# Expert numbers earlier, a half mask, and an attention output product in three fp32r passes

## What was changed

The output product reads weights and rows as a high part (rounded to fp32r) and a low part (the rest), in three passes: high by high, low by high, high by low. GpSimd makes the parts of the weights and the low part of the rows; ScalarE makes the high part of the rows with a second copy. VectorE orders the experts and writes their numbers before it turns the first expert's rows. For the selected and window units the mask product covers only the columns of the diagonal block, behind the scores. The high parts of the weights take ring places, so parts 8 to 12 are loaded later; one more part of expert 0 is loaded before the numbers are needed (`AHEAD` 6), and places are dealt out in another order (`TURN_BACK`). Changes of counts that only follow from these are left out.

```diff
@@ -66,6 +66,8 @@
 N_QV = len(Q_MADE)
+OUT_PARTS = (*((kind, 0, q) for q in range(4) for kind in ("high", "low")), *(("rows", 0, q) for q in range(4)),
+             *((kind, 1, q) for q in range(4) for kind in ("high", "low")), *(("rows", 1, q) for q in range(4)))
 N_PLACE = ((6, 0), (6, 2), (0, 0), (0, 2), (1, 0), (1, 2), (6, 0))
@@ -100,12 +102,13 @@
 TURN_ROWS = {(0, 0): 1, (0, 3): 2, (2, 1): 3, (3, 1): 4, (4, 1): 5, (4, 3): 6, (5, 3): 7}
-AHEAD = 5
+AHEAD = 6
 SENT = (*STREAM[:16], *STREAM[32:32 + AHEAD], *STREAM[16:32], *STREAM[32 + AHEAD:])
...
 EARLY = {13: (8192, 3), 14: (14848, 3), 16: (9728, 4)}
-SENT_FIRST = (*range(13), 20, 13, 14, 16, 15, 17, 18, 19)
+TURN_BACK = {17: (1, 0), 22: (0, 42), 24: (0, 0), 38: (0, 0)}
+SENT_FIRST = (*range(8), 19, 13, 14, 16, 21, 8, 9, 10, 11, 12, 15, 17, 18, 20)
 assert 4 * sum(WIDE) == FFE and SPILL % (32 * SPILL_G) == 0
@@ -253,8 +256,7 @@
                 continue
-            if n == 32 + AHEAD:
-                home, end = 0, 0
+            home, end = TURN_BACK.get(n, (home, end))
             while end + size > LENGTHS[home]:
@@ -279,6 +281,7 @@
         w_hi = [over(f"w_hi{n}", [P, ITEM], at_arena + 4 * at) for n, at in enumerate((12288, 8192))]
+        a_xhi, a_xlo = over("a_xhi", [P, TB, KD, P], at_xs), f_xlo
         q_xhi = ring_lo[6][:, 2 * QUART:4 * QUART].rearrange("p (k t) -> p k t", k=KD)
...
@@ -510,6 +513,11 @@
             return ring[:, i, a], w_hi[(i + 1) % 2][:, a], ring_lo[i][:, a]
+
+        def a_quarter(c, q):
+
+            i, a = (I_OUT + c) % SLOTS, slice(QUART * q, QUART * q + QUART)
+            return ring[:, i, a], ring_lo[4 + c][:, a], ring_lo[i][:, a]

...
@@ -693,13 +701,13 @@
                     sp.wait_ge(heads_ok, 8)
-                if n == 15:
+                if n == 8:
                     sp.wait_ge(res_ps, 11)
-                if n == 18:
+                if n == 10:
                     sp.wait_ge(res_ps, 12)
+                if n == 19:
+                    sp.wait_ge(s_ps, UNITS)
                 if n == 20:
-                    sp.wait_ge(s_ps, UNITS)
-                if n == 21:
                     sp.wait_ge(lg_ps, 2)
@@ -780,6 +788,22 @@
                     inverse_rms(S_C, 1, DH, kc_ss, 1, kc_rs)
+            pool.wait_ge(q_ps, 4)
+            for n, (kind, c, q) in enumerate(OUT_PARTS):
+                if kind == "rows":
+                    pool.wait_ge(heads_ok, NG * c + q + 1)
+                    ks, ts = slice(2 * q, 2 * q + 2), slice(P * c, P * c + P)
+                    pool.tensor_tensor(a_xlo[:, ks, ts], xT[:, ks, ts], a_xhi[:, c, ks, :].bitcast(F32),
+                                       ALU.subtract).then_inc(out_parts, 1)
+                    continue
+                whole, high, low = a_quarter(c, q)
+                if kind == "high":
+                    i = I_OUT + c
+                    pool.wait_ge(slot_full[i % SLOTS], full(i))
+                    pool.tensor_copy(high, whole).then_inc(out_parts, 1)
+                else:
+                    pool.wait_ge(out_parts, n)
+                    pool.tensor_tensor(low, whole, high.bitcast(F32), ALU.subtract).then_inc(out_parts, 1)
             norm(3)
...
@@ -1144,6 +1168,8 @@
                 act.wait_ge(heads_ps, NG * tb + g + 1)
+                act.activation(a_xhi[:, tb, 2 * g:2 * g + 2, :],
+                               heads_bank(g).rearrange("p (k t) -> p k t", k=2), ACT.Copy)
                 act.activation(xT[:, 2 * g:2 * g + 2, P * tb:P * tb + P],
@@ -1798,15 +1824,19 @@
             step(dve.tensor_reduce(m_at, wide8, AX.X, ALU.add))
+            step(dve.tensor_tensor(m_Q, m_at.unsqueeze(2).broadcast_to(square),
+                                   cf[:, C_TBL + 3 * NE:C_TBL + 4 * NE].unsqueeze(1).broadcast_to(square), ALU.is_equal))
+            step(dve.tensor_tensor(wide8, m_Q.rearrange("p e q -> p q e"), numbers.unsqueeze(1).broadcast_to(square),
+                                   ALU.mult))
+            step(dve.tensor_reduce(m_order, wide8, AX.X, ALU.add))
+            dve.tensor_copy(m_exp[:, :], m_order).then_inc(route_ready, 1)
             dve.wait_ge(wr_in, 80)
...
                                   gain[:, G_ROWS:G_ROWS + KD].unsqueeze(2).broadcast_to([P, KD, 32]),
-                                  ALU.mult).then_inc(rows_ready, 1)
-            step(dve.tensor_tensor(m_Q, m_at.unsqueeze(2).broadcast_to(square),
-                                   cf[:, C_TBL + 3 * NE:C_TBL + 4 * NE].unsqueeze(1).broadcast_to(square), ALU.is_equal))
+                                  ALU.mult).then_inc(xt_ready, 1)
             tables = cf[:, C_TBL:C_TBL + 3 * NE].rearrange("p (n q) -> p n q", n=3)
@@ -1823,10 +1853,6 @@

-            step(dve.tensor_tensor(wide8, m_Q.rearrange("p e q -> p q e"), numbers.unsqueeze(1).broadcast_to(square),
-                                   ALU.mult))
-            step(dve.tensor_reduce(m_order, wide8, AX.X, ALU.add))
-            dve.tensor_copy(m_exp[:, :], m_order).then_inc(route_ready, 1)
             step(dve.tensor_tensor(m_key, m_all, m_tab[:, 1, :], ALU.subtract))
@@ -2354,12 +2380,13 @@
                            start=True, stop=False)
-                    if j % 2 == 0 and br is not None:
-                        mm(dst[:, j // 2, :], cb[:, 0:P], cb[:, P:3 * P].unsqueeze(1).broadcast_to([P, 2, 2 * P]),
-                           start=True, stop=False)
                     q = b_qT[0:DA, GRP * g + j, P * tb:P * tb + P]
                     k = b_kT[0:DA, 0:2, g, 0:P] if br is None else b_kT[0:DA, br, g, :]
-                    last = mm(dst[:, j // 2, 256 * (j % 2):256 * (j % 2) + 256], q, k, start=False, stop=j % 2 == 1)
+                    last = mm(dst[:, j // 2, 256 * (j % 2):256 * (j % 2) + 256], q, k,
+                              start=br is not None and j % 2 == 0, stop=br is None and j % 2 == 1)
+                    if j % 2 and br is not None:
+                        last = mm(dst[:, j // 2, :].rearrange("p (n t) -> p n t", n=2)[:, :, P:2 * P], cb[:, 0:P],
+                                  cb[:, 2 * P:3 * P].unsqueeze(1).broadcast_to([P, 2, P]), start=False, stop=True)
                 if 3 in js:
@@ -2412,14 +2439,17 @@

-            def out_half(j, ks=range(KD)):
+            def out_half(j, pieces=range(3 * KD)):

                 tb, c = divmod(j, 2)
-                arrived(I_OUT + c)
-                for k in ks:
-                    last = mm(bank[:, OUT_BANK[j], :], xT[:, k, P * tb:P * tb + P], cols(I_OUT + c)[:, k, :],
-                              start=k == 0, stop=k == KD - 1)
-                    if k == KD - 1:
+                for n in pieces:
+                    kind, k = divmod(n, KD)
+                    part = ("high", c, k // 2), ("low", c, k // 2), ("rows", tb, k // 2)
+                    pe.wait_ge(out_parts, OUT_PARTS.index(part[kind]) + 1)
+                    w = a_quarter(c, k // 2)[2 if kind == 1 else 1][:, 512 * (k % 2):512 * (k % 2) + 512]
+                    x_ = a_xlo[:, k, P * tb:P * tb + P] if kind == 2 else a_xhi[:, tb, k, :]
+                    last = mm(bank[:, OUT_BANK[j], :], x_, w, start=n == 0, stop=n == 3 * KD - 1)
+                    if n == 3 * KD - 1:
                         last.then_inc(res_ps, 1)
@@ -2465,9 +2495,9 @@
                     pe.wait_ge(heads_ok, 4)
-                    out_half(0, range(0, 1))
+                    out_half(0, range(0, 4))
                 if u == 11:
-                    out_half(0, range(2, 3))
+                    out_half(0, range(8, 12))
                 attend(u - 1)
@@ -2488,9 +2518,9 @@
                 if u == 10:
-                    out_half(0, range(1, 2))
+                    out_half(0, range(4, 8))
                 if u == 11:
-                    out_half(0, range(3, 4))
+                    out_half(0, range(12, 16))
                 if u == 1:
@@ -2502,7 +2532,7 @@
                 turn(u)
-            out_half(0, range(4, 8))
+            out_half(0, range(16, 24))
             attend(UNITS - 1)
@@ -2511,10 +2541,10 @@
             turn_rows(0, 3, 4, 4)
-            out_half(3, range(0, 4))
+            out_half(3, range(0, 12))
             pe.wait_ge(h_ready, 11)
             turn_rows(1, 0, 0, 4)
-            out_half(3, range(4, 8))
+            out_half(3, range(12, 24))
             pe.wait_ge(wr_in, 80)
@@ -2586,7 +2616,7 @@
                         if p == 0 and ph == 0 and k == 0:
-                            pe.wait_ge(rows_ready, g + 1)
+                            pe.wait_ge(xt_ready, g + 1)
                         last = block_product(bank_of(p, ph, g), g, k, w, c, p % 2)
...
```

(14 more changed lines are left out.)

## What the kernel has to compute

```python
# attention, layer 1: three branches (compressed, selected, window), gated and summed per head
s_w = einsum(q, k_win) * scale - slopes * dist          # masked: causal, inside the window
o = gb[..., 0:1] * o_c + gb[..., 1:2] * o_s + gb[..., 2:3] * o_w
h = h + o.reshape(B, S, 1024) @ w_out                   # the attention's output product

# experts, layer 1
logits = rms_norm(h) @ w_router                         # 8 experts
vals, idx = lax.top_k(logits, 2); wts = softmax(vals)
for e in range(8):                                      # gate/up 1024 -> 2 x 3584, down 3584 -> 1024
    out = out + combine[..., e:e+1] * (silu(xn @ w_g[e]) * (xn @ w_u[e])) @ w_down[e]
```

## The kernel as it stood

| what | value |
|---|---|
| median time | 1398.36 us |
| the profiled execution, its span | 1398.13 us, 1396.3 us |
| PE busy in the span | 1343.7 us (96%) |
| experts' products: L2563 from the ring, from the arena | 444.6 us, 92.7 us |
| experts' products: L2570 from the ring, from the arena | 232.2 us, 41.9 us |
| PE waiting for expert weights, 545 us to the end: L2570 ring, L2570 arena, L2563 | 9.8, 5.8, 0.6 us |
| of these, between 1100 us and the end | all |
| output product L2420: records, median of one, first and last start | 64, 592 ns, 504.4 and 539.5 us |
| GpSimd busy in the span | 55.0 us (4%) |
| GpSimd cast of 128x1024 (L756) | 1041 ns |
| DMA, mean over 600 to 1350 us | 418 to 420 GB/s |

### One profiled run, no edit

How to read it: one execution, slowest core, us unless ns; L and a number is a source line. 1 busy time by engine, 2 the same in 40 slices (tenths; PEclk the granted TensorE clock), 3 DMA queues, 4 the chain that set the end, 5 groups by cost and what they waited for, 6 DMA issues and landing times.

```text
span 1396.3 us, 31042 instructions
## 1 busy us (share of the span) xinstructions
PE 1343.7 (96%) x13775; PEld 775.7 (56%) x13775; DVE 456.5 (33%) x716; ACT 290.4 (21%) x537; POOL 55.0 (4%) x92
## 2 busy tenths in 40 slices
PE   7999999999999899999999999999999998999986
PEld 6988778888777654434544354345345433335533
DVE  5789755554765854302000110110120011010011
ACT  4845444443652531000000000000000000000000
POOL 1100100000012000000000000000000000000010
PEclk9999999999999999999999999999999999999999
DMA  9433395546600924999999999999999999999994
GB/s 364 176 121 121 121 301 181 181 151 182 189 2 1 382 101 153 385 412 420 419 420 417 419 420 417 420 419 417 420 420 415 417 420 420 421 417 419 420 419 199
DMA packets 109790, 437.01 MB, mean 313 GB/s; under 512 B 10598, under 2 KB 37263, under 8 KB 78931
## 3 DMA queue, kind: packets, MB, share of 16 engines
q1 hardware_dynamic: 104680, 428.90, 77.8%
q0 software_dynamic: 2016, 5.66, 1.0%
q10 hardware_dynamic: 2954, 0.40, 0.2%
HBM read 431.26 MB, written 3.68 MB: 311 GB/s over the span
## 4 chain that ended last, share of the span: by engine, by line
PE 83%; DVE 6%; DMA 5%; SPq 3%; issue 1%; POOL 1%; ACT 0%; DVEq 0%; ACTq 0%
PE bank L2563 36%; PE bank L2570 16%; PE bank L2157 9%; PE bank L2174 4%; PE bank L2068 3%; SPq L684 3%; PE bank L2029 2%; DMA ring<-in_moe_w_down 2%; PE bank L2420 2%; DMA ring<-in_moe_w_gu 2%; PE bank L2051 2%; PE bank L2243 2%; PE bank L2544 1%; PE bank L2101 1%; DMA ring<-in_hgrn_w_in 1%
## 5 line engine op out<-in xcount | busy, mean ns | idle before, releaser
L2563 PE MATMUL bank<-ring,xT 128*32 128x384 f32 (+1 forms) x4688 | 444.6, 538 | 0.6 <-DMA ring<-in_moe_w_gu 0.6
L2563 PEld LDWEIGHTS bank<-ring,xT 128*32 128x32 f32 x4688 | 153.7, 110 | 283.1 <-issue 277.1
L2570 PE MATMUL bank<-ring,arena 128*32 128x256 f32 x4192 | 232.2, 379 | 9.8 <-DMA ring<-in_moe_w_down 9.8
L1919 DVE TENSOR_TENSOR arena<-arena,bank 128x384 f32<-128x384 f32 (+1 forms) x44 | 26.2, 594 | 627.9 <-PE bank L2563 627.9
L2570 PEld LDWEIGHTS bank<-ring,arena 128*32 128x32 f32 x4192 | 135.6, 110 | 106.1 <-DMA ring<-in_moe_w_down 19.4
L1396 DVE TENSOR_TENSOR ring_lo<-ring,f_whi 128x1024 fp32r<-128x1024 f32 x66 | 80.6, 1226 | 74.4 <-ACT f_whi L981 74.4
L1195 ACT ACTIVATE arena<-bank 128x384 f32<-128x384 f32 (+1 forms) x44 | 23.9, 544 | 377.3 <-PE bank L2563 377.3
L1201 ACT ACTIVATE arena<-bank 128x256 f32<-128x256 f32 x21 | 8.1, 385 | 418.4 <-PE bank L2570 417.8
L2563 PE MATMUL bank<-arena,xT 128*32 128x512 f32 (+1 forms) x944 | 92.7, 543 | 0.0
L981 ACT ACTIVATE f_whi<-ring 128x1024 fp32r<-128x1024 f32 x66 | 69.8, 1062 | 78.4 <-PE bank L2157 48.1
L2563 PEld LDWEIGHTS bank<-arena,xT 128*32 128x32 f32 x944 | 30.9, 110 | 58.1 <-issue 56.2
(11 more groups left out here) (331 smaller groups left out, 1362.7 us busy)
## 6 DMA issues: line engine op xcount, KB each, us to landing
ring<-in_moe_w_gu SPq DMA_DIRECT2D x105, 1024.0 KB, 26.1
ring<-in_moe_w_down SPq DMA_DIRECT2D x94, 1024.0 KB, 26.7
ring<-in_moe_w_gu SPq DMA_DIRECT2D x109, 768.0 KB, 22.7
arena<-in_moe_w_gu SPq DMA_DIRECT2D x23, 1024.0 KB, 26.4
ring<-in_ffn_w_gu SPq DMA_DIRECT2D x22, 1024.0 KB, 7.8
arena<-in_moe_w_down SPq DMA_DIRECT2D x18, 1024.0 KB, 27.3
ring<-in_hgrn_w_in SPq DMA_DIRECT2D x16, 1024.0 KB, 15.3
arena<-in_moe_w_gu SPq DMA_DIRECT2D x19, 768.0 KB, 21.9
```

The lines of the kernel that those rows point to most:

```text
L2563: last = mm(bank[32 * j:32 * j + 32, b, 0:WIDE[c]], m_xt[:, x, g, k, :], w[:, WIDE[c] * j:WIDE[c] * j + WIDE[c]], start=k == 0, stop=k == ...
L2570: last = mm(bank[32 * j:32 * j + 32, y, 0:256], x[:, b, :], w[:, b % 2, 256 * j:256 * j + 256], start=c == 0 and b == 0, stop=c == 1 and b ...
```

## A guess before measuring

From about 557 us DMA and TensorE race, the weight stream setting the end; gains of 2.5 (loaded part), 5.7 (output product) and 0.6 (half mask) less 1 make about 8 us: 1390.5 us, range 1385 to 1397.

## On the chip

Slower: a run takes 0.56% more time than it did.

The kernel became slower: 1406.95 us, the median of six runs (1401.98 to 1410.45), against 1398.5 us before (six runs, 1396.71 to 1399.59). The ratio is 1.0056, with a 95% interval from 1.0041 to 1.0071. The forecast was 1390.5 us.

The account below looks back on a forecast made before the run.

Parts of the forecast that it names:

- 1 us off for ScalarE's second copy and for GpSimd in VectorE's way: Term of the sum: 1 us subtracted from the gain for ScalarE's added copy and GpSimd's passes hindering VectorE.
- The price of a GpSimd pass: GpSimd's sixteen 128x1024 passes, from about 465 to 505 us, judged by one such cast of 1.04 us.
- still ready in time: GpSimd has from about 465 to 505 us for its sixteen passes and should finish in time.
- The output product in three fp32r passes: Before the experts: a half takes 5.54 us in 24 fp32r passes instead of 6.96 us; four halves save 5.7 us.
- The one more loaded part: Expert weight stream: one more 1 MB part already loaded carries through, 2.5 us at 420 GB/s.
- the earlier numbers: After the ranking: expert numbers come about 7 us earlier, not counted because an earlier stream would only wait for ring space.
- that hole: Weight stream at 588 us: falls to 41 GB/s for want of ring space, freed by TensorE's progress through expert 1.
- The half mask: Some six units on the attention chain: about 0.1 us saved at each, 0.6 us, an estimate.
- The other side: Attention chain: GpSimd's passes slow VectorE's links or come late, holding TensorE back over 12 us; 1403 us; slower 0.08.

## Looking back

### Why the prediction was wrong

The main cause of the slower time is GpSimd's eight 128x1024 subtractions, which make the low parts of the output weights in the middle of the attention. They hold VectorE, whose operations are the links of the attention's chain. With the low parts filled with zeros instead of subtracted, and everything else of the change kept, the kernel took 1394.38 us, ratio 0.9962 (0.9945 to 0.9979) to the kernel before; the change itself has 1.0056 (1.0041 to 1.0071). With the subtractions alone added to a kernel without parts the ratio went from 0.9974 to 1.0052.

**The step that failed** is a term of the sum: the forecast took "1 us off for ScalarE's second copy and for GpSimd in VectorE's way". In the profiled execution the stretch from the turn at about 460 us to the first piece of the output product on the chain grew by 12.8 us (58.21 against 45.43). It splits into three parts:

- Up to the maxima at 477.52 us, 0.4 us (17.33 us from the turn, 16.93 before). Two VectorE links were held here as well, for 2.1 us together, but in the kernel before the chain of this part ran mostly through TensorE, so little of it counts.
- From these maxima to the turn at 498.17 us, 9.4 us (20.65 us, 11.27 before). In the kernel before every link of the chain here is VectorE's. Six of them were held and took 10.5 us instead of 2.6, and two copies started 1.5 us later in all, behind a held operation with a scalar: together the whole 9.4 us. A 128x4 product took 2.10 us instead of 0.17 and ended within 0.02 us of the subtraction that had started before it. With the subtractions replaced by fills of zeros the same stretch took 12.83 us.
- From that turn to the next maxima, 3.0 us (7.88 us, 4.85 before), with no GpSimd pass under way. Here it is the clock: while TensorE sat idle 4.29 us behind the held VectorE products its granted clock fell to 0.50, 1.2 GHz, and it stayed there from 485 to almost 505 us. In the kernel before it is 1.00 there.

Another 1.1 us went between the ranking and the experts, where the clock was 0.50 or little above it for longer. The account of the profiled execution is then 1.3 us ahead at the first turn, 12.8 us lost to the output product, 5.0 us gained by it, 1.1 us lost before the experts and 3.7 us gained from there to the end: 3.9 us slower (span 1400.2 us, 1396.3 before). The medians are 8.5 us apart, and no trace shows the rest.

How much of the loss would be left with the clock up is open: 36 unused transposes in TensorE's gaps did not hold it up, since it fell elsewhere, and the kernel kept a ratio of 1.0043 (1.0023 to 1.0063). The spread of the change's six runs (clock 0.989 in the fastest, 0.981 in the slowest) goes with the clock, but no run isolates that. Not every fall of the clock is GpSimd's: with the fp32 product put back and no GpSimd pass there, the clock was 0.70 from 465 to 470 us.

**The price of a GpSimd pass** was taken from the one cast of 128x1024 in the profile, 1.04 us. The casts did take 1.04 us. A subtraction reads two operands and took 2.94 us on average, 2.14 us where GpSimd ran nothing but subtractions, back to back. They were still ready in time, at 496 us, and the output product never waited for them; the profile puts one wait of 0.4 us down to the low part of the rows. The Trainium skill, "GPSIMD Engine Reference", section 3.1, gives 4497 ns for an addition of two operands of 2048 fp32 elements, from which 2.25 us for 1024 is an estimate. The trace with subtractions alone, 2.14 us, bears it out.

**What holds VectorE.** With fills in place of the subtractions, GpSimd busy 21.7 us but reading nothing, VectorE's 128x1024 product took 1225 ns as before, and the kernel's ratio was 1.0002 (0.9992 to 1.0012). With the subtractions alone it took 1555 ns, and the ratio was 1.0052 (1.0035 to 1.0068). So what holds these products is not that GpSimd is busy, but that it reads SBUF while VectorE reads two operands there. The Trainium skill, "SBUF — State Buffer", section "Who interferes with whom", states this: the two engines share a pair of ports, held for a whole instruction, and a VectorE operation with two SBUF inputs collides with a GpSimd operation that reads SBUF, not with one that only writes. These traces agree.

It is not the whole cost. Operations that read one tensor and a scalar were held too, by the subtractions (one of 128x16 on the chain took 2.20 us instead of 0.17) and by the fills (1.30 us). Without any GpSimd pass the kernel's ratio was 0.9974 (0.9955 to 0.9993), so of the 0.78% that the subtractions alone cost, about 0.28% came with the fills as well, though the two intervals overlap a little. And where the passes fall matters: the subtractions alone were over by 480.2 us, and the stretch from maxima to turn behind them took 11.28 us, as without them.

**What was right.** The output product in three fp32r passes was forecast to gain 5.7 us. From its first piece on the chain to the ranking the profile shows 32.62 us instead of 37.59, a gain of 5.0 us, and 0.232 us a record in the dense part, as forecast. The one more loaded part was to carry 2.5 us through: from the experts' first product to the end the kernel took 840.7 us instead of 844.4, and in the kernels of the experiments, which all keep that part, 840.3 to 842.2, so 2.2 to 4.1 us. No run takes the part away alone, so its share of this is not shown. That the earlier numbers would not be worth their 7 us fits as well: they came 4.85 us behind the start of the ranking instead of 11.73, and the DMA stream then fell to 16 GB/s at about 597 us, where SyncE waited for places in the ring to come free. In the kernel before, the lowest slice of that hole, 41 GB/s, starts at 590.0 us, not at 588 as the forecast read it.

**What was worth nothing.** The half mask was forecast to save about 0.1 us a unit. From maxima to maxima a late unit took 4.80 us with it and 4.82 us without. On the chain of that unit the mask shrank from 0.32 to 0.12 us, but the scores' own products took 1.06 us instead of 0.88.

**The other side** was named in the forecast, GpSimd's passes slowing VectorE's links and holding TensorE back by over 12 us, at 1403 us, and given a chance of 0.08. The mechanism was seen and its size came close (12.8 us on that stretch); what was missing was to price it from the rows. In the kernel before, the chain from 478.44 to 489.71 us consists of VectorE's links alone, so a pass that holds one of them there is on the path, and the subtractions were planned for that time.

### What to carry to other kernels

Before work is moved to an idle GpSimd, look at what VectorE does at that time: if its operations are links of the chain and take two operands from SBUF, a GpSimd pass that reads SBUF can add up to its own length to the chain, whatever the size of the VectorE operation. In this kernel the part of the chain that is all VectorE's grew by 9.4 us with casts and subtractions beside it, and by 1.6 us with casts and fills. So keep such passes short, or put them where TensorE sets the pace, and do not take fills as free: here they held operations with a scalar. And price a GpSimd pass by one with the same number of operands.

### What was not expected of the hardware

- A VectorE operation of four numbers a partition, 0.17 us by itself, takes 2.10 us when a GpSimd subtraction is under way, and ends with it: what is lost follows what is left of the pass that holds it, not its own length.
- GpSimd fills, which read nothing, do hold some VectorE operations: a 128x4 operation with a scalar took 356 ns on average instead of 170, while the products of two tensors kept 165 ns. The Trainium skill, "SBUF — State Buffer", section "Who interferes with whom", lists copies, casts and operations with a scalar as able to take the shared ports; the run agrees for operations with a scalar.
- During a gap of 4.29 us in TensorE's work its granted clock fell to half, and it stayed there for 20 us, though VectorE was no longer held for the last 8 of them.
